# Weights of one expert per layer in a room of their own, and the routing stretch ahead of the expert loop in another order

## The chip, the cores and the metric

One core of one Trainium2 chip runs the kernel. The metric is the device time of one execution in microseconds; runs of the kernel before gave 1191.54, 1192.55 and 1193.91, median 1192.55.

## The reference, cut to what matters

One step of a two-layer encoder over 320 rows of 1024 values (256 of a prompt, 64 of a sample). Layer 0 is an RWKV-7 mixer and a mixture of experts, layer 1 windowed attention and a mixture of experts. The change lies in the mixture, which is computed once in each layer:

```python
lg = t @ wg                                # 4 groups; the best one is gi, its softmax gp
le = (t @ we).reshape(S, 4, 8)[gi]         # 8 experts of that group
tv, ti = top_k(softmax(le), 2)             # the two best of the 8
cw = one_hot(gi * 8 + ti) * (tv / sum(tv) * gp)
gu = einsum('sd,edf->sef', t, w_gu)        # 32 experts, w_gu 1024 x 512 each
hid = silu(gu[..., :256]) * gu[..., 256:] * cw
return einsum('sef,efd->sd', hid, w_down)  # w_down 256 x 1024 each
```

All is float32.

## The kernel before, in words

Every engine's program is written out by hand; each of the functions called `moe(l)` is one engine's share of the mixture in layer `l`. `Engine.wait` waits on a semaphore count of the engine that made a thing, `settle` waits for the engine's own last instruction, and `Banks.open` gives TensorE the next of eight PSUM banks and waits until what lay there has been read.

**Routing, ahead of the loop.** VectorE norms and modulates the rows into `hT`. TensorE makes the router's logits, and turns `hT` into rows of tokens (`htok`, three tiles of 128, 128 and 64 tokens, two halves each), which ScalarE copies out of PSUM (L1505). From the logits VectorE finds the group and the two experts in a chain of small operations (L1894 to L1943); in its middle it needs two Exps of ScalarE ("route exp", L1510 to L1513), which before stand behind all six row copies. ScalarE then rounds the rows to `hpart[:, 0]` ("htok high", L1518), and GpSimd subtracts that from the rows to get `hpart[:, 1]` ("htok low", `rows_split`, L685). The mask of chosen experts goes to TensorE, which counts ranks (L1090); VectorE turns them into places and into the matrices `pick`, for each of two halves of the 640 sorted places (L1957). `keep_busy(n)` is n multiplications into a bank that nobody reads.

**The gather.** TensorE multiplies the rows' high and low parts by `pick` (L1107): two halves of places, eight chunks of the model's width, three tiles, two parts, 96 in all, in groups of four banks that are opened together. ScalarE copies the even chunks to `xall`, VectorE the odd ones.

**The loop.** Eight steps of four experts, 64 places each; step k has the experts 4k to 4k+3, weights in four slots of `ring` (4096 words of gate-up, 2048 of down). TensorE per step: `gate_up(k, 0)`, `scatter(k-1)`, `hid_turn(k, 0)`, `slots_turn`, `gate_up(k, 1)`, `down(k, 0)`, `hid_turn(k, 1)`, `weights(k+1)`, `down(k, 1)`. Each `down` has two halves of 512 columns; ScalarE copies a half out rounded, VectorE subtracts what is left (`remainder`), and the next step's scatter uses both. `hid_turned` (L2016) is VectorE's copy of the turned hidden rows, which `down` waits for.

**SyncE** issues the weights. In `again` it waits until a slot's half has been used (`gu_half`, `gu_made`, `down_made`) and loads the next step's expert there; seven such rounds follow the first four experts, which are loaded before the loop. Where the routing needs more than 64 places for an expert, the eight steps are run again.

## Time and profile before

| | us |
|---|---|
| median of the runs | 1192.55 |
| the profiled execution | 1190.82 |
| its span, first to last instruction | 1188.8 |
| TensorE busy | 1060.0 (89%) |
| VectorE busy | 526.6 (44%) |
| ScalarE busy | 310.4 (26%) |
| GpSimd busy | 35.5 (3%) |
| mean granted TensorE clock | 0.962 of full |
| HBM read | 293.77 MB |

Busy times are sums over the whole span, in which stages with different limits follow each other: the routing and loop of layer 0 lie at 436 to 716 us, those of layer 1 at 889 to 1169. A row of a timeline is a run of like instructions: where it starts, the busy time of all, how many (x), and in brackets how long the engine had been idle and for whom.

### The profile page before, as it was taken

To read this page: it belongs to the slowest core of one execution; us is meant where nothing else is said; L and a number is where in the kernel's file an instruction comes from. 1 tells how busy PE (TensorE), PEld (TensorE's weight loads), DVE (VectorE), ACT (ScalarE), POOL (GpSimd) and SP (SyncE) were. 2 spreads that over 40 slices of the span, in tenths; PEclk is the share of its full clock that TensorE was granted. 3 is DMA by queue.
4 is the path that set the end of the run, shared out by engine and by line. 5 is a ranking of instruction groups with operands and counts; after the bars stand their busy time and mean duration, and the time that the engine had idled before them with its cause. 6 is when DMAs were issued, how large, how long until landed. Compare 5 with 4: busy or idle time off the path is not lost.

```text
span 1188.8 us, 21649 instructions
## 1 busy us (share of the span) xinstructions
PE 1060.0 (89%) x8705; PEld 632.0 (53%) x8705; DVE 526.6 (44%) x1384; ACT 310.4 (26%) x589; POOL 35.5 (3%) x43
## 2 busy tenths in 40 slices
PE   5479998999885996899999999899896999999996
PEld 3136665788882545544444446556673644444444
DVE  2540448667445047244444335134348344344335
ACT  2112231122221014322322212143314332222212
POOL 2000000000000002000000000000002000000001
PEclk9689999999998998999999999999998999999999
DMA  8731330762409681399999997455540199999991
GB/s 232 236 141 71 101 111 22 255 232 74 145 7 361 266 351 43 151 421 422 422 421 422 422 357 290 148 220 192 234 186 28 47 423 422 422 422 422 422 388 45
DMA packets 55233, 297.09 MB, mean 250 GB/s; under 512 B 7028, under 2 KB 8408, under 8 KB 23416
## 3 DMA queue, kind: packets, MB, share of 16 engines
q1 hardware_dynamic: 53072, 290.18, 61.7%
q0 software_dynamic: 1888, 5.79, 2.0%
q8 instruction: 57, 0.93, 0.3%
q14 instruction: 16, 0.13, 0.0%
q10 hardware_dynamic: 200, 0.06, 0.0%
HBM read 293.77 MB, written 2.24 MB: 249 GB/s over the span
## 4 chain that ended last, share of the span: by engine, by line
PE 71%; DMA 14%; DVE 10%; ACT 2%; issue 2%; SPq 1%; POOL 0%; DVEq 0%; ACTq 0%; POOLq 0%
PE bank L806 16%; PE bank L1144 16%; DMA ring<-in_moe_w_gu 9%; PE bank L930 8%; PE bank L1170 7%; PE bank L1184 5%; DVE work L1641 4%; DMA ring<-in_ada_w 4%; PE bank L744 3%; PE bank L1107 2%; PE bank L942 2%; PE bank L795 1%; ACT work L1373 1%; PE bank L1313 1%; DVE ring L1641 1%
## 5 line engine op out<-in xcount | busy, mean ns | idle before, releaser
L1144 PE MATMUL bank<-ring,work 128*64 128x512 f32 x1024 | 230.6, 602 | 7.7 <-DMA ring<-in_moe_w_gu 7.6
L806 PE MATMUL bank<-work,ring 128*128 128x320 f32 x768 | 219.9, 444 | 9.1 <-DMA ring<-in_rw_w_rkv 6.9
L806 PEld LDWEIGHTS bank<-work,ring 128*128 128x128 f32 x768 | 146.6, 194 | 83.8 <-issue 20.1
L1144 PEld LDWEIGHTS bank<-ring,work 128*64 128x64 f32 x1024 | 75.6, 138 | 146.6 <-issue 145.0
L1170 PE MATMUL bank<-ring,work 128*64 128x512 f32 x512 | 116.1, 595 | 7.7 <-DVE work L2018 7.7
L1373 ACT ACTIVATE work<-bank 128x320 f32<-128x320 f32 (+6 forms) x112 | 56.5, 541 | 223.5 <-PE bank L930 47.5
L2012 DVE SCALAR_TENSOR_TENSOR work<-work,small,bank 128x256 f32<-128x256 f32 x32 | 21.8, 680 | 194.3 <-ACT work L1543 111.5
L1184 PEld LDWEIGHTS bank<-parts_rounded 128*128 128x128 f32 x512 | 75.2, 188 | 15.0 <-issue 11.4
L1184 PE MATMUL bank<-parts_rounded 128*128 128x320 f32 x512 | 81.3, 315 | 0.1
L2031 DVE SCALAR_TENSOR_TENSOR x_res<-bank,mod,x_res 128x256 f32<-128x256 f32 (+1 forms) x256 | 75.8, 377 | 0.0
L1170 PEld LDWEIGHTS bank<-ring,work 128*64 128x64 f32 x512 | 35.9, 137 | 72.9 <-issue 72.9
L2024 DVE TENSOR_TENSOR parts_rounded<-bank,parts_rounded 128x512 fp32r<-128x512 f32 x64 | 44.1, 689 | 62.0 <-ACT parts_rounded L1554 62.0
L930 PEld LDWEIGHTS bank<-ring 64*64 64x64 f32 x1920 | 62.9, 135 | 9.7 <-issue 7.7
L930 PE MATMUL bank<-ring 64*64 64x64 f32 x1920 | 65.2, 219 | 1.8 <-issue 1.0
L1373 ACT ACTIVATE ring<-bank 128x512 f32<-128x512 f32 (+3 forms) x63 | 35.3, 561 | 119.8 <-PE bank L930 58.2
L1554 ACT ACTIVATE parts_rounded<-bank 128x512 fp32r<-128x512 f32 x64 | 38.2, 597 | 70.6 <-PE bank L1170 70.6
L744 PE MATMUL bank<-ring,cs 128*32 128x512 f32 x320 | 42.6, 628 | 11.4 <-DMA ring<-in_ada_w 10.3
L1647 DVE SCALAR_TENSOR_TENSOR work<-work,vec 128x320 f32<-128x320 f32 x48 | 22.6, 546 | 52.8 <-PE bank L806 47.7
L1538 ACT COPY work<-work 128x512 f32 x64 | 39.4, 625 | 14.5 <-issue 14.5
L1641 DVE TENSOR_TENSOR work<-work 128x320 f32<-128x320 f32 (+8 forms) x66 | 40.4, 626 | 1.8
L1373 ACT ACTIVATE work<-x_res 128x640 f32<-128x640 f32 x20 | 14.8, 738 | 83.9 <-DVE x_res L1647 49.2
L786 PE MATMUL bank<-const 128*128 128x320 f32 x108 | 35.1, 479 | 0.0
(241 smaller groups left out, 1145.3 us busy)
## 6 DMA issues: line engine op xcount, KB each, us to landing
ring<-in_moe_w_gu SPq DMA_DIRECT2D x128, 1024.0 KB, 16.3
ring<-in_moe_w_down SPq DMA_DIRECT2D x64, 1024.0 KB, 17.4
ring<-in_ada_w SPq DMA_DIRECT2D x32, 1024.0 KB, 5.7
ring<-in_rw_w_rkv SPq DMA_DIRECT2D x6, 2048.0 KB, 7.8
ring<-in_ada_w SPq DMA_DIRECT2D x4, 2048.0 KB, 29.0
work<-in_kv_ada_w SPq DMA_DIRECT2D x8, 1024.0 KB, 8.3
work<-in_ada_w SPq DMA_DIRECT2D x8, 1024.0 KB, 8.4
ring<-in_rw_w_o SPq DMA_DIRECT2D x2, 2048.0 KB, 11.0
```

Of the source, the lines that this page charges most:

```text
L744: ins = mm(pb[32 * n:32 * n + 32, :], cs[:, c, :], w[:, 512 * n:512 * n + 512], c == 0, c == C - 1, tile_position=(0, 32 * n))
L806: ins = mm(pb[:, 0:T], w512(s)[:, c, 128 * (m % 4):128 * (m % 4) + 128], src[:, c, :], c == 0, c == C - 1)
L930: ins = mm(pb[r, cols], l[r], m[r], k == 0, k == len(terms) - 1)
L1144: ins = mm(ps[3 + 4 * u][64 * v:64 * v + 64, :], xe[:, u, c, 64 * v:64 * v + 64], w512(2 * u + v)[:, c, :], c == 0, c == C - 1)
L1170: ins = mm(ps[4 + n][64 * v:64 * v + 64, :], hidT[:, u, f, 64 * v:64 * v + 64], w[:, D * f + 512 * n:D * f + 512 * n + 512], f == 0, f == 1)
L1184: ins = mm(pb[:, 0:T], dpart[:, u, n, P * c:P * c + P], selT[:, u, :], u == 0 and n == 0, u == 1 and n == 1)
L1373: ac.did(eng.activation(out, in_, f, **kw), *keys)
L1538: eng.copy(xe[:, u, :, 64 * v:64 * v + 64], xall[:, :, bass.ds(at, SLOTS)]).then_inc(S["xe_ready"], 1)
L1554: eng.activation(dpart[:, u, 0, 512 * n:512 * n + 512], ps[4 + n][:, :], ACT.Copy).then_inc(S["hi_ready"], 1)
L1641: op(eng.tensor_tensor(out, a, b, o_), *keys)
L2024: eng.tensor_tensor(dpart[:, u, 1, a], ps[4 + n][:, :], dfull[:, u, 0, a], ALU.subtract).then_inc(S["lo_ready"], 1)
L2031: ins = eng.scalar_tensor_tensor(x[:, c, t0:t0 + n], ps[(6, 1, 2)[c % 3]][:, t0:t0 + n], mod[:, l, r, 40 + c:40 + c + 1], x[:, c, t0:t0 + ...
```

## The change

- Expert 4 gets a room of its own: gate-up in `work` behind `xe` (six of its eight chunks) and in the room of the mixer's state (two), down in a new tile `fifth_down`. The room that GpSimd's transfer descriptors have is cut to 8192 bytes a partition. SyncE loads all three pieces (`fifth`) ahead of the loop: in layer 0 once the modulation `EARLY + 1` has been turned, in layer 1 once the rows are turned. Step 1 uses them; slot 0 gets expert 8 in the first round and nothing in the second.
- The low parts are subtracted by VectorE, between the picks of the two halves, behind `posn` and the rank's maximum, which move there too, as does the turned modulation of layer 0. GpSimd keeps a memset.
- ScalarE runs an Exp on a constant ahead of the logits, and the two Exps of the routing stand between the row copies of the second and the third tile.
- In the gather each bank is opened at its own chunk; the first half of places goes in groups of seven chunks and one, the second in four and four. ScalarE copies all chunks of the first half, the even ones of the second. The fillers before the gather change in number and place.
- `hid_turn(k, 1)` stands between the halves of `down(k, 0)`, and VectorE copies it ahead of the first remainder.

```diff
+            def fifth(l):
+                rows_ = i["moe_w_gu"][l, 4].rearrange("(p c) n -> p c n", p=P)
+                eng.dma_start(fifth_gu[0], rows_[:, 0:6]).then_inc(moe_sems[l]["fifth_in"], 16)
+                eng.dma_start(fifth_gu[1], rows_[:, 6:8]).then_inc(moe_sems[l]["fifth_in"], 16)
+                eng.dma_start(fifth_dn[:, :].rearrange("p (f n) -> p f n", f=2),
...
                     middle_loads(range(MSTEPS + 13, MSTEPS + 16))
+                    sp.wait("modT", EARLY + 1)
+                else:
+                    sp.wait("htok", l, 2, 1)
+                fifth(l)
...
-                with eng.Fori(0, EXP // 4 - 1) as k:
-                    again(2 * k + 1, 4 * k + 2, 4 * k + 4)
+                BESIDE_FIFTH = ((1, 1), (0, 4), (2, 2), (3, 3))
+                AFTER_FIFTH = ((1, 1), (2, 2), (3, 3))
+                again(1, 2, 4, BESIDE_FIFTH)
+                again(3, 6, 8, AFTER_FIFTH)
+                with eng.Fori(0, EXP // 4 - 3) as k:
+                    again(2 * k + 5, 4 * k + 10, 4 * k + 12)
...
-            rows_split(0)
...
+                keep_busy(5 if l else 2)
                 if l == 0:
                     mod_turn(EARLY + 1)
-                keep_busy(6 if l else 5)
+                    keep_busy(1)
                 for hf in range(2):
-                    for c4 in (range(0, 4), range(4, C)):
-                        pbs = [bank.open("rows", l, c, hf) for c in c4]
+                    for cc in (((0, 1, 2, 3, 4, 5, 6), (7,)) if hf == 0 else ((0, 1, 2, 3), (4, 5, 6, 7))):
+                        pbs = {}
                         for part in range(2):
-                            for c, pb in zip(c4, pbs):
+                            for c in cc:
+                                if part == 0:
+                                    pbs[c] = bank.open("rows", l, c, hf)
+                                pb = pbs[c]
...
-                    down(k, 0)
+                    down(k, 0, n0, by_fifth, (0,))
                     hid_turn(k, 1)
+                    down(k, 0, n0, by_fifth, (1,))
                     if not last:
                         weights(k + 1, e + 4)
-                    down(k, 1)
+                    down(k, 1, n0, by_fifth)
...
+                act(small[:, 15:16], cst("ones")[:, 0:1], ACT.Exp)
                 act(lgT[0:36, :], pk("logits", l)[0:36, 0:T], ACT.Copy, ("read", "logits", l), ("logits ready", l))
...
                 for j, (t0, k) in enumerate(TILES):
+                    if j == 2:
+                        ac.wait("group max", l)
+                        ac.wait("top2", l)
+                        act(rt[:, 6:9, 0:4], rt[:, 3:6, 0:4], ACT.Exp)
+                        act(rt[:, 36, 0:3], rt[:, 35, 0:3], ACT.Exp, ("route exp", l))
...
                 for hf in range(2):
-                    for c in range(0, C, 2):
+                    for c in range(0, C, 1 + hf):
...
+                    if hf == 0:
+                        tt_(posn[:, :, :], rank, msk[:, :, :], M)
+                        op(eng.tensor_reduce(small[:, 0:1], pb[:, 96:96 + EXP], AX.X, ALU.max), ("read", "rank", l))
+                        if l == 0:
+                            late_turned(EARLY + 1)
+                        for j in range(3):
+                            ve.wait("htok high", l, j)
+                            tt_(hpart[:, 1, j, :], htok[:, 1, j, :], hpart[:, 0, j, :].bitcast(F32), ALU.subtract,
+                                ("htok low", l, j))
...
                     hidden(k, 1)
+                    hid_turned(k, 1)
                     remainder(k, 0, 0)
-                    hid_turned(k, 1)
                     remainder(k, 0, 1)
...
-        nc = bacc.Bacc("TRN2", target_bir_lowering=False, num_devices=1)
+        nc = bacc.Bacc("TRN2", target_bir_lowering=False, num_devices=1, dynamic_dma_scratch_size=8192)
```

## Rows read from the trace of the kernel before

**Rows 1.** The page, part 2: GB/s in 40 equal slices of the span.

```profile
GB/s 232 236 141 71 101 111 22 255 232 74 145 7 361 266 351 43 151 421 422 422 421 422 422 357 290 148 220 192 234 186 28 47 423 422 422 422 422 422 388 45
```

**Rows 2.** Chain of waits, 480 to 700: start, us, what.

```profile
525.62 7.02 PE bank L1144 x32
...
630.53 25.18 DMA ring<-in_moe_w_gu
```

**Rows 3.** Timeline of VectorE, 436 to 500: start, busy us, line, tiles, count [idle before].

```profile
437.61 2.89 DVE L1641 TENSOR_TENSOR work<-x_res,rstd 128x960 f32<-128x960 f32 x2
...
454.30 0.17 DVE L1914 TENSOR_REDUCE work<-work 128x3 f32<-128x12 f32 x1 [2.06 <-ACT work L1373]
...
454.98 7.53 DVE L1641 TENSOR_TENSOR work<-work 128x3 f32<-128x3 f32 x7
...
465.44 0.98 DVE L1644 TENSOR_SCALAR pick_rounded<-work 128x320 fp32r<-128x320 f32 x3
466.45 1.48 DVE L1647 SCALAR_TENSOR_TENSOR pick_rounded<-work,pick_rounded 128x320 fp32r<-128x320 f32 x3
```

**Rows 4.** Timeline of GpSimd, 425 to 500.

```profile
455.43 6.96 POOL L690 TENSOR_TENSOR parts_rounded<-work,parts_rounded 128x1024 fp32r<-128x1024 f32 x3 [19.54 <-ACT parts_rounded L1373]
```

**Rows 5.** Timeline of ScalarE, 436 to 500.

```profile
446.30 0.43 ACT L1373 ACTIVATE work<-bank 36x320 f32<-36x320 f32 x1 [4.92 <-PE bank L1066]
446.96 5.62 ACT L1373 ACTIVATE work<-bank 128x512 f32<-128x512 f32 x6 [0.22 <-PE bank L1079]
452.59 1.28 ACT L1373 ACT_TABLE_LOAD   x1
...
470.76 0.44 ACT L1373 ACTIVATE work<-bank 128x320 f32<-128x320 f32 x1 [13.10 <-PE bank L1107]
```

**Rows 6.** Timeline of TensorE, 436 to 500.

```profile
462.87 0.34 PE L1090 MATMUL bank<-work 128*128 128x32 bf16 x6 [8.82 <-DVE work L1935]
...
468.12 14.85 PE L1107 MATMUL bank<-pick_rounded,parts_rounded 128*128 128x320 f32 x96
...
487.42 8.78 PE L1144 MATMUL bank<-ring,work 128*64 128x512 f32 x32
```

**Rows 7.** Timeline of VectorE, 885 to 960.

```profile
907.50 0.17 DVE L1914 TENSOR_REDUCE work<-work 128x3 f32<-128x12 f32 x1 [1.96 <-ACT work L1373]
...
908.19 7.53 DVE L1641 TENSOR_TENSOR work<-work 128x3 f32<-128x3 f32 x7
...
958.80 0.67 DVE L2012 SCALAR_TENSOR_TENSOR work<-work,small,bank 128x256 f32<-128x256 f32 x1 [5.35 <-ACT work L1550]
```

**Rows 8.** TensorE's waits, 486 to 716: total us, times, longest.

```profile
PE bank L1170 <- DVE work L2018: 3.9, 8, 0.7
PE bank L1144 <- DMA ring<-in_moe_w_gu: 3.8, 4, 1.3
```

**Rows 9.** Timeline of TensorE, 485 to 520.

```profile
508.58 0.44 PE L1153 MATMUL bank<-const,work 128*128 128x128 f32 x2
...
509.61 3.65 PE L1170 MATMUL bank<-ring,work 128*64 128x512 f32 x16 [0.46 <-DVE work L2018]
```

**Rows 10.** Windows: us, busy PE, PEld, DVE, ACT, POOL, then PEclk, DMA share, GB/s.

```profile
490.00:495.00 5.00, 5.00 (x22) 1.86 (x20) 0.00 (x0) 0.00 (x0) 0.00 (x0) 0.88 0.20 41
...
700.00:705.00 5.00, 5.00 (x26) 1.51 (x22) 1.37 (x2) 0.98 (x2) 0.00 (x0) 1.00 0.72 298
```

**Rows 11.** Timeline of all engines, 1165 to 1189.

```profile
1180.56 2.73 POOL L656 DMA_DIRECT2D out<-work  x5 [0.54 <-DVE work L2153]
```

**Rows 12.** Windows, columns as in rows 10.

```profile
460.00:462.00 2.00, 0.00 (x0) 0.00 (x0) 2.00 (x2) 0.00 (x0) 2.00 (x2) 0.50 0.00 0
...
468.00:470.00 2.00, 2.00 (x14) 1.84 (x14) 1.96 (x6) 0.00 (x0) 0.00 (x0) 1.00 0.00 0
...
488.00:489.00 1.00, 1.00 (x6) 0.45 (x4) 0.12 (x1) 1.00 (x1) 0.00 (x0) 0.50 0.00 0
```

**Rows 13.** Timeline of TensorE, 880 to 960.

```profile
951.25 7.09 PE L1144 MATMUL bank<-ring,work 128*64 128x512 f32 x32
```

More of the change, by code:

```diff
@@ L599, in moe_loads @@
                     with eng.Fori(0, extra) as p:
-                        with eng.Fori(0, EXP // 4) as k:
-                            again(16 * p + 2 * k + 15, 32 * p + 4 * k + 30, 4 * k)
+                        again(16 * p + 15, 32 * p + 30, 0)
+                        again(16 * p + 17, 32 * p + 34, 4, BESIDE_FIFTH)
+                        again(16 * p + 19, 32 * p + 38, 8, AFTER_FIFTH)
+                        with eng.Fori(0, EXP // 4 - 3) as k:
+                            again(16 * p + 2 * k + 21, 32 * p + 4 * k + 42, 4 * k + 12)
                 return extra
@@ L683, in cleared @@
                 pl.did(eng.memset(htok[64:128, 1, 2, :], 0.0), ("htok padded", l))
-            def rows_split(l):
-                pl.settle()
-                for j in range(3):
-                    pl.wait("htok high", l, j)
-                    pl.did(eng.tensor_tensor(hpart[:, 1, j, :], htok[:, 1, j, :], hpart[:, 0, j, :].bitcast(F32), ALU.subtract),
-                           ("htok low", l, j))
             pl.wait("shift row")
@@ L717, in _ @@
             cleared(1)
-            rows_split(1)
             for hf in range(2):
@@ L1135, in slots_turn, with gu_of, landed, gate_up @@
                         ins.then_inc(S["selT_made"], 1)
-                def gate_up(k, u):
+                def gu_of(s, c, by_fifth):
+                    if s == 0 and by_fifth:
+                        return fifth_gu[c // 6][:, c % 6, :]
+                    return w512(s)[:, c, :]
+                def landed(kind, part, k, u, n0, by_fifth):
+                    if u == 0:
+                        if by_fifth:
+                            eng.wait_ge(S["fifth_in"], 48)
+                        else:
+                            eng.wait_ge(S[f"{kind}_in0{part}"], 16 * n0 + 16)
+                    for s in ((1,) if u == 0 else (2, 3)):
+                        eng.wait_ge(S[f"{kind}_in{s}{part}"], 16 * k + 16)
+                def gate_up(k, u, n0, by_fifth):
                     eng.wait_ge(S["xe_ready"], 4 * k + 2 * u + 2)
@@ L1140, in gate_up @@
                         if c % 4 == 0:
[L1141 to L1142 removed]
+                            landed("gu", "ab"[c // 4], k, u, n0, by_fifth)
                         for v in range(2):
                             ins = mm(ps[3 + 4 * u][64 * v:64 * v + 64, :], xe[:, u, c, 64 * v:64 * v + 64],
[L1145 removed]
+                                     gu_of(2 * u + v, c, by_fifth), c == 0, c == C - 1)
                         if c == 3:
@@ L1155, in hid_turn, with down @@
                     ins.then_inc(S["hT_made"], 1)
-                def down(k, u):
+                def down(k, u, n0, by_fifth, halves=(0, 1)):
                     eng.wait_ge(S["hT_ready"], 2 * k + u + 1)
@@ L1160, in down @@
                         eng.wait_ge(S["selT_ready"], 2 * k + 2)
-                    for v in range(2):
-                        eng.wait_ge(S[f"dn_in{2 * u + v}"], 16 * k + 16)
-                    for n in range(2):
+                    landed("dn", "", k, u, n0, by_fifth)
+                    for n in halves:
                         if u == 1:
@@ L1168, in down @@
                                 s = 2 * u + v
-                                w = ring[:, s * SLOT + 4096:(s + 1) * SLOT]
+                                w = fifth_dn if s == 0 and by_fifth else ring[:, s * SLOT + 4096:(s + 1) * SLOT]
                                 ins = mm(ps[4 + n][64 * v:64 * v + 64, :], hidT[:, u, f, 64 * v:64 * v + 64],
@@ L1186, in scatter, with experts @@
                         ins.then_inc(S["y_made"], 1)
-                def experts(k, e, first, last):
-                    gate_up(k, 0)
+                def experts(k, e, n0, first, last, by_fifth=False):
+                    gate_up(k, 0, n0, by_fifth)
                     if not first:
@@ L1509, in moe @@
                             ("read", "htok", l, j, hf))
-                ac.wait("group max", l)
-                ac.wait("top2", l)
-                act(rt[:, 6:9, 0:4], rt[:, 3:6, 0:4], ACT.Exp)
-                act(rt[:, 36, 0:3], rt[:, 35, 0:3], ACT.Exp, ("route exp", l))
                 ac.settle()
@@ L1964, in moe @@
                             ("picked", l, hf, j))
-                tt_(posn[:, :, :], rank, msk[:, :, :], M)
-                op(eng.tensor_reduce(small[:, 0:1], pb[:, 96:96 + EXP], AX.X, ALU.max), ("read", "rank", l))
+                    if hf == 0:
[7 more added lines that the diff above has]
+                                ("htok low", l, j))
                 ve.settle()
@@ L1977, in moe @@
                 if l == 0:
-                    late_turned(EARLY + 1)
                     ve.wait("mod used", C * MIDDLE - 1)
                 op(eng.memset(xall[:, :, ROWS:RP], 0.0))
-                for hf in range(2):
+                for hf in (1,):
                     for c in range(1, C, 2):
```

42 lines of the change are left out of this document (23 added, 19 removed).

## The prediction, as put on record before the result

> **What bounds the kernel now.** I read the page's rows of slices first, then the chain of waits, then TensorE, VectorE, ScalarE and GpSimd in the two stretches ahead of the expert loops, then the loops. The bandwidth row shows the two loops as plateaus of about 422 GB/s and next to nothing in the slice ahead of each (43 GB/s in slice 16, 28 and 47 in slices 31 and 32) [rows 1]. The chain runs through TensorE in the loop's steps, and in the last two steps through one piece of 25 us each of `ring<-in_moe_w_gu` (the first of the two stands in the rows): there the weight stream decides [rows 2]. One step takes 27.4 us of TensorE. Its four experts are 12.58 MB (4 x 3 x 1.049 MB), which at 421.6 GB/s take 29.8 us. TensorE starts with the first four experts loaded, so it loses its lead by 2.4 us a step and waits at the end: 3.8 us in four waits, beside 3.9 us in eight waits for VectorE's copy of the turned hidden rows [rows 8].
>
> Ahead of the loop VectorE decides. In layer 0 it idles 2.06 us for ScalarE's Exps, and then seven tiny operations take 7.53 us [rows 3]; the operation before them takes 0.17. Just then GpSimd runs its three subtractions, 6.96 us from 455.43 to 462.39 [rows 4], and VectorE's seven end at 462.51. Layer 1 repeats it: 1.96 idle, 7.53 for seven [rows 7]. TensorE starts the rank 0.1 us after the mask, following 8.82 us of idling, and the gather 0.2 us after the first half's picks (466.45 + 1.48 = 467.93) [rows 3, 6]. What comes off VectorE here comes off the end.
>
> **The change, part by part.**
>
> *Low parts to VectorE, ahead of the loop.* With no GpSimd arithmetic beside them I price the seven operations at 0.2 us each, 1.4 instead of 7.5: 6.1 us off each layer. The bounds are 0 (they were slow for another reason) and 6.9 (all that GpSimd was busy). Three subtractions come to VectorE. No row has a 128x1024 one there; the nearest is two tensor-tensor operations of 960 and 1600 elements in 2.89 us, 1.13 ns an element, hence 1.16 each and 3.5 in all; GpSimd's 2.32 each, 7.0 in all, is the upper end. I take 3.5, the same engine and operation. They stand between the two halves' picks, behind a product and a maximum (0.4 us) and in layer 0 the turned modulation (0.3), so the last low part is there about 4.2 us after the first picks in layer 0 and 3.9 in layer 1.
>
> *Order of the gather.* The first half now runs seven chunks' high parts, 21 multiplications, before it needs a low one. At 14.85 us for 96 [rows 6] that is 0.155 each, 3.2 us. Two of three tiles of chunk 0's low part (0.3 us) can go before the last: TensorE stands for 0.7 us in layer 0 and 0.4 in layer 1. This is the subtractions' only cost on the path; with no cover it would be all 3.5. The second half's picks (2.5 us, as the first half's from 465.44 to 467.93) now end 6.7 us after the first half's, while TensorE comes to them at 8 us. Each bank is waited for alone: with seven chunks open the rank's bank is needed again, and its last reading was moved ahead. ScalarE copies all eight first-half chunks, 0.44 us each [rows 5] against a new chunk every 0.46; if that cover failed, it costs four copies, 1.8 us.
>
> *Exps between row copies.* The early Exp puts the table load (1.28 us) into ScalarE's idle 4.92 us ahead of the logits [rows 5]. Four of six row copies end at 446.96 + 4 x 0.94 = 450.7; the Exps then wait for the second maximum, about 451.6, and take 0.3. VectorE gets there at 452.3, so its wait goes: 2.0 us in either layer (bounds 0 and 2.06). Behind the Exps stand two row copies and three high parts: they end at 456.8, three us before the gather wants them. TensorE's fillers fall from 5 to 3 and from 6 to 5, nothing on the path.
>
> Sum ahead of the loop: layer 0 2.0 + 6.1 - 0.7 = 7.4; layer 1 2.0 + 6.1 - 0.4 = 7.7; together 15.1 us. Late next is the gather itself and then the unchanged tail (last copies, passes, selection).
>
> *Expert 4's own home.* 3.15 MB leave each loop's stream: 7.46 us at 421.6 GB/s. They are loaded before, in layer 0 from about 458 us (SyncE waits for the turned modulation, which comes a copy and a turn after ScalarE's high parts at 456.8), in layer 1 earlier, behind the row turns, and both times in the slices that move little [rows 1]: 7.5 us and a landing, done by 468, with the loop at 480. Three issues are added to SyncE's queue, ahead of the reloads, which wait for the loop anyway. Without that cover the 7.46 us stay in the stream.
>
> The stream now runs from 494.5 (41 GB/s over 490 to 495 is half a us of flow) to 703.5 (298 of 421.6 over 700 to 705) [rows 10]: 209 us, just 28 experts. So it never idles, and 27 experts would save all 7.46. But the second batch now has only three experts. The first batch ends 29.8 us after the start, at 524.3 on the old axis, slot 1's two halves at 529.3. The next pieces need slots 2 and 3, free at the middle of step 1's second block, 525.62 + 3.5 [rows 2], 0.5 earlier by the edit below. At the loop's start release to flow took 2.7 us (487.42 + 4.4 to 494.5) [rows 6, 10]. So the stream idles until 531.3, 2.0 us: I take 7.46 - 2.0, 5.45 with the roundings (bounds 0 and 7.46).
>
> *Turn between down halves.* The turn and the weights take 0.5 us, then come 0.46 us of waiting [rows 9]; with the turn earlier that wait goes, 3.9 us per layer. The added order holds the second half of `down` until the second hidden rows are there: they end at 958.80 + 0.67 = 959.47 [rows 7], while the first half, 1.8 us long, runs from the block's end at 951.25 + 7.09 = 958.3 [rows 13] to 960.1: 0.6 us of room. VectorE's remainder falls behind the turned copy (0.4 us), still ahead of its reader.
>
> TensorE alone would thus gain 3.8 + 3.9 = 7.7 us per loop, the stream 5.45; the later one decides: 5.45, twice 10.9. The turn's edit shows hardly at all: it only lets TensorE reach the stream sooner.
>
> *Descriptor room halved.* Only GpSimd's own transfers could notice. Its last five issues take 2.73 us [rows 11]; bounds 0 and 2.7, I take 0, as all its other issues stand beside long waits.
>
> Sum: 15.1 + 10.9 = 26.0 us. The profiled execution took 1190.8 us (its span 1188.8), so 1164.8; the median is 1.7 above it: **1166.5 us**.
>
> **Rivals.** (A) *The stream saves nothing*: the room opened in batch two closes as idle time, or expert 4 lands late. For it: release to flow takes 2.7 us, and the third pair of pieces is tight. Against: 5 us of pieces would have to be late. The loops then keep their end: gain 15.1, 1177.5 us.
> (B) *VectorE takes over GpSimd's slowness*: 2.32 us per subtraction. The last low part comes 7.7 us after the picks, TensorE stands 4.2 us instead of 0.7, and the second half's picks come 2.2 later than needed; about 4.5 us a layer: gain 17, 1175.5. Against: VectorE's own rate.
> (C) *VectorE was not slowed by GpSimd*: 12.2 us stay: 1178.7. Against: both stretches end within 0.2 us of each other.
> (D) *The clock, slower than before.* TensorE's granted clock was 0.50 at 460 to 462 after the long idling and 1.00 at 468 to 470 [rows 12], and again 0.50 at 488 to 489 after the loop's short idle pieces, where a block takes 8.78 us instead of 7.0 [rows 2, 6, 12]. The new stretch has short idle pieces instead of the long one: about 0.7 us ahead of the rank (454.05 to 454.7), and more of them between fewer fillers until the picks at 459.8. If both gathers ran at 1.2 GHz throughout, each costs its 14.85 us once more, 29.7: 3.7 slower than before, 1196.2. It decides only where nearly all of both gathers is low. Against: in the old kernel the clock came back between 462 and 468, on fillers alone, and the gather was run at 2.4 GHz. One low stretch as at 488 costs 1.8 us a layer, 1170.1, still the forecast.
> The Trainium skill's "TensorE: Matmul & The Clock Gate", section "HAM oscillation — how this bites in real kernels", says that a kernel whose TensorE waits between its groups of matmuls can fall to the half clock again and again. By that rule alone this change would trade one long fall for several; the rows at 488 agree that short pieces can do it, the gather's do not show it. By it the time would be that of one low stretch a layer.
> The held second half of `down` costs 16 times what the hidden rows come too late; with 0.6 us of room I give it no case of its own.
>
> **How the numbers follow.** Forecast (gain 20 to 32): 0.78. A 0.07, B 0.06, C 0.02, D 0.04; still more (the whole 7.46 per loop) 0.03. The likeliest case by itself spans 1160 to 1172.5; reaching to B, the range is 1160 to 1176 and leaves A, C, D and most of the rest of the larger gain out, about 0.15. Faster or slower counts from 0.2%, 2.4 us: faster 0.93, same 0.03, slower 0.04.
>
> **What will show it.** No arithmetic on GpSimd; the seven operations near 1.4 us; no VectorE idle ahead of the sum of Exps; the gather starting some 8 us earlier in each layer, with a stand of under 1 us after its 21st multiplication. In the loops: no 0.46 us wait at `down`, a dip in the stream's bandwidth some 40 us after the loop's start, waits for gate-up weights left only in the last step, and loops 5 to 6 us shorter. The forecast fails if a loop is as long as before, if the three subtractions take over 2 us each, or if the granted clock is 0.5 through a gather.

## The result, and the profile after

The changed kernel takes 1157.28 us (median of four runs, 1154.9 to 1158.4) beside 1193.23 of the kernel before: a ratio of 0.9695, interval 0.9669 to 0.9721. The gain is 35.9 us where 26.0 were forecast; the time lies 2.7 us under the low end of the range. The direction and the places of the gain were as forecast, its size in the loops was not.

The profiled execution took 1154.9 us (span 1153.1; the one before 1190.8 and 1188.8). I cut both spans at the first mean-square matmul ahead of the mixture, at the loop's first gate-up block and at the first matmul behind the loop:

| us | before | after | gain | forecast |
|---|---|---|---|---|
| ahead of the loop, layer 0 | 57.71 | 50.00 | 7.7 | 7.4 |
| ahead of the loop, layer 1 | 56.34 | 47.46 | 8.9 | 7.7 |
| loop, layer 0 | 227.58 | 219.02 | 8.6 | 5.45 |
| loop, layer 1 | 227.53 | 219.47 | 8.1 | 5.45 |
| all that the change doesn't touch | 619.6 | 617.2 | 2.5 | 0 |
| span | 1188.8 | 1153.1 | 35.7 | 26.0 |

Of the 9.7 us too little, 5.7 lie in the loops, 1.5 ahead of them and 2.5 in stages that both kernels have in common.

VectorE ahead of the loop of layer 0 and, from 887.91 on, of layer 1 (timeline: start, busy us, line, tiles, count, idle before):

```profile
447.26 0.23 DVE L1908 COPY work<-bank 128x72 f32<-128x72 f32 x1 [2.07 <-PE bank L1088]
...
451.85 0.17 DVE L1948 TENSOR_REDUCE work<-work 128x3 f32<-128x12 f32 x1
...
452.53 1.25 DVE L1675 TENSOR_TENSOR work<-work 128x3 f32<-128x3 f32 x7
...
457.73 1.48 DVE L1681 SCALAR_TENSOR_TENSOR pick_rounded<-work,pick_rounded 128x320 fp32r<-128x320 f32 x3
...
460.19 0.27 DVE L1675 TENSOR_TENSOR mod<-bank,vec 128x16 f32<-128x16 f32 x2 [0.72 <-PE bank L768]
460.38 3.49 DVE L1675 TENSOR_TENSOR parts_rounded<-work,parts_rounded 128x1024 fp32r<-128x1024 f32 x3
...
887.91 1.25 DVE L1675 TENSOR_TENSOR work<-work 128x3 f32<-128x3 f32 x7
...
894.77 3.49 DVE L1675 TENSOR_TENSOR parts_rounded<-work,parts_rounded 128x1024 fp32r<-128x1024 f32 x3
```

The sum of Exps (L1948) has no idle time in front of it any more, where [rows 3] had 2.06 us. The seven tiny operations take 1.25 us instead of 7.53, and the three subtractions 3.49.

TensorE in the same two stretches, to the loops' first blocks, and below them one window in layer 0 (from 457 to 460; the last three figures are the granted clock as a share of full speed, the DMA share and GB/s):

```profile
456.80 2.50 PE L800 MATMUL bank<-const 128*128 128x320 f32 x4 [2.26 <-ACT work L1405]
...
460.35 14.55 PE L1125 MATMUL bank<-pick_rounded,parts_rounded 128*128 128x320 f32 x96
...
478.05 0.23 PE L1144 MATMUL bank<-work 128*128 128x6 bf16 x3 [1.00 <-DVE work L2035]
478.94 0.23 PE L1144 MATMUL bank<-work 128*128 128x6 bf16 x3 [0.66 <-DVE work L2035]
479.24 7.09 PE L1175 MATMUL bank<-ring,work 128*64 128x512 f32 x32
...
893.81 4.24 PE L1125 MATMUL bank<-pick_rounded,parts_rounded 128*128 128x320 f32 x23 [1.10 <-DVE pick_rounded L1681]
898.31 10.98 PE L1125 MATMUL bank<-pick_rounded,parts_rounded 128*128 128x320 f32 x73 [0.26 <-DVE parts_rounded L1675]
...
912.93 0.23 PE L1144 MATMUL bank<-work 128*128 128x6 bf16 x3 [0.67 <-DVE work L2035]
913.33 7.09 PE L1175 MATMUL bank<-ring,work 128*64 128x512 f32 x32 [0.17 <-issue]
...
457.00:460.00 3.00, 3.00 (x9) 2.11 (x10) 2.44 (x8) 0.00 (x0) 0.00 (x0) 0.50 0.00 0
```

In layer 1 the gather stands 0.26 us after 23 multiplications, for the last low part; in layer 0 it doesn't stand, because it starts late: it is queued behind fillers that waited until 456.80 for ScalarE's copy of the modulation rows, and that then ran, with the turned modulation, at half clock (0.50 from 457 to 460). The loop's first block takes 7.09 us in both layers; before it took 8.78 [rows 6].

The loop of layer 0: TensorE's waits from 478 to 699 and, in the last three lines, from 912 to 1134 (total us, times, longest); behind them the stream in windows.

```profile
PE bank L1144 <- DVE work L2035: 1.7, 2, 1.0
PE bank L1184 <- DVE work L2052: 1.3, 1, 1.3
...
PE bank L1184 <- DVE work L2052: 1.3, 1, 1.3
PE bank L1144 <- DVE work L2035: 1.3, 2, 0.7
PE bank L1175 <- DMA ring<-in_moe_w_gu: 0.5, 1, 0.5
```

```profile
480.00:485.00 5.00, 5.00 (x26) 1.77 (x24) 0.00 (x0) 1.07 (x1) 0.00 (x0) 1.00 0.20 43
...
515.00:520.00 5.00, 5.00 (x30) 1.94 (x30) 3.08 (x17) 0.77 (x2) 0.00 (x0) 1.00 0.88 364
520.00:525.00 5.00, 5.00 (x26) 1.57 (x24) 1.07 (x3) 0.98 (x2) 0.00 (x0) 1.00 0.97 369
...
685.00:690.00 5.00, 4.96 (x24) 1.44 (x22) 1.70 (x3) 1.41 (x3) 0.00 (x0) 1.00 0.54 223
```

The four waits for gate-up weights and the eight for the turned hidden rows of [rows 8] are gone; one wait of 0.5 us for weights is left, in layer 1. Counted as if it always ran at the full rate, the stream flows from 484.5 to 687.65 (the first and the last window hold half a us and 2.65 us of such flow) with a dip from 515 to 525, where 57.6 and 52.6 GB/s of 421.6 are missing, 1.3 us. In all it takes 203.1 us for 27 experts, which need 201.5 at 421.6 GB/s: 1.6 us of idling. It starts 5.25 us after the loop's first block; before it was 7.1 (487.42 to 494.5).

### The profile page after: what moved, and what is told of

The parts are those of the page before. It is cut to its first block, busy times and chain, and to the rows that moved or that the text cites. A ratio compares the mean times of both kernels' runs of the same rounds, so it can differ in the third digit from the quotient of the medians.

```text
span 1153.1 us, 21524 instructions
## 1 busy us (share of the span) xinstructions
PE 1056.8 (92%) x8699; PEld 626.1 (54%) x8699; DVE 517.8 (45%) x1382; ACT 312.3 (27%) x599; POOL 21.6 (2%) x37
## 3 DMA queue, kind: packets, MB, share of 16 engines
HBM read 293.77 MB, written 2.24 MB: 257 GB/s over the span
## 4 chain that ended last, share of the span: by engine, by line
PE 78%; DVE 10%; DMA 8%; ACT 2%; issue 1%; SPq 0%; ACTq 0%; POOL 0%; DVEq 0%; POOLq 0%
PE bank L1175 18%; PE bank L820 16%; PE bank L1200 9%; PE bank L944 9%; PE bank L1214 7%; DMA ring<-in_ada_w 4%; DVE work L1675 4%; PE bank L758 3%; PE bank L1125 2%; DMA ring<-in_moe_w_gu 2%; PE bank L956 2%; PE bank L809 2%; PE bank L1345 1%; DVE ring L1675 1%; PE bank L1297 1%
## 5 line engine op out<-in xcount | busy, mean ns | idle before, releaser
L820 PEld LDWEIGHTS bank<-work,ring 128*128 128x128 f32 x768 | 146.5, 194 | 84.1 <-issue 20.3
L1175 PEld LDWEIGHTS bank<-ring,work 128*64 128x64 f32 x992 | 72.2, 137 | 128.8 <-issue 127.5
L1405 ACT ACTIVATE work<-bank 128x320 f32<-128x320 f32 (+6 forms) x120 | 59.6, 533 | 204.9 <-PE bank L944 49.3
L1214 PEld LDWEIGHTS bank<-parts_rounded 128*128 128x128 f32 x512 | 75.2, 188 | 15.1 <-issue 11.4
L1200 PEld LDWEIGHTS bank<-ring,work 128*64 128x64 f32 x496 | 33.9, 136 | 55.7 <-issue 48.8
L758 PE MATMUL bank<-ring,cs 128*32 128x512 f32 x320 | 42.7, 630 | 11.5 <-DMA ring<-in_ada_w 10.4
L1584 ACT ACTIVATE work<-bank 128x256 f32<-128x256 f32 x16 | 6.2, 384 | 101.8 <-PE bank L1175 101.8
L1675 DVE TENSOR_TENSOR work<-const_phase,bank 128x320 f32<-128x320 f32 x10 | 4.9, 487 | 62.7 <-PE bank L1283 51.1
```

The costliest lines, as they stand in the source:

```text
L758: ins = mm(pb[32 * n:32 * n + 32, :], cs[:, c, :], w[:, 512 * n:512 * n + 512], c == 0, c == C - 1, tile_position=(0, 32 * n))
L820: ins = mm(pb[:, 0:T], w512(s)[:, c, 128 * (m % 4):128 * (m % 4) + 128], src[:, c, :], c == 0, c == C - 1)
L1175: ins = mm(ps[3 + 4 * u][64 * v:64 * v + 64, :], xe[:, u, c, 64 * v:64 * v + 64], gu_of(2 * u + v, c, by_fifth), c == 0, c == C - 1)
L1200: ins = mm(ps[4 + n][64 * v:64 * v + 64, :], hidT[:, u, f, 64 * v:64 * v + 64], w[:, D * f + 512 * n:D * f + 512 * n + 512], f == 0, f == 1)
L1214: ins = mm(pb[:, 0:T], dpart[:, u, n, P * c:P * c + P], selT[:, u, :], u == 0 and n == 0, u == 1 and n == 1)
L1405: ac.did(eng.activation(out, in_, f, **kw), *keys)
```

## The experiments

Each is the changed kernel with one part put back, unless it says otherwise. Ratios are to the kernel before, which was run beside it; stage times, layers 0 and 1, are cut as above. The changed kernel again: ratio 0.971 (0.9687 to 0.9733), 1159.57 us; stages 50.06 and 47.44, loops 219.55 and 219.78.

> The changed kernel once more, unchanged. Theory 1 (the change itself keeps TensorE's clock up ahead of the loops): again no stretch at the lower clock at either loop's start, the first gate-up block 7.1 us, 1155 to 1158. Theory 2 (where the clock falls is the luck of an execution, and the first profile was lucky): one or both first blocks take 8.8 us, or low stretches show elsewhere in the attention, each 1.4 to 1.8 us; the span then is 1155 to 1158 instead of 1153.

It repeats within 0.6 us in every stage of the change, and both first blocks took 7.09 us again. That is theory 1's case, but for layer 0 the runs below don't bear it out. Its attention stage, which no edit touches, took 165.0 us, in the first profile 167.6, before the change 169.2, and over all profiles 165.0 to 169.5.

**No home for expert 4.**

```diff
-                    sp.wait("modT", EARLY + 1)
-                else:
-                    sp.wait("htok", l, 2, 1)
-                fifth(l)
...
-                again(1, 2, 4, BESIDE_FIFTH)
-                again(3, 6, 8, AFTER_FIFTH)
-                with eng.Fori(0, EXP // 4 - 3) as k:
-                    again(2 * k + 5, 4 * k + 10, 4 * k + 12)
+                with eng.Fori(0, EXP // 4 - 1) as k:
+                    again(2 * k + 1, 4 * k + 2, 4 * k + 4)
```

> The changed kernel, with expert 4 loaded through the ring again (28 experts in the stream). Theory 1 (without the home the stream decides again, as before): both loops wait for gate-up weights at the end, each about 6.5 us longer than the 219.2 and 219.6 us now, 13 in all: ratio to before about 0.980, some 1170. Rival (the prediction's term): 5.45 a loop, 10.9 in all, 0.979 to 0.978. Rival (TensorE decides either way, the home buys nothing): as the changed kernel, 0.970.

1172.21 us, 0.9822 (0.9795 to 0.9849); loops 225.56 and 225.43, 6.5 and 6.0 longer, with first blocks of 7.09 us. TensorE's waits, both layers, and the stretch in which the changed kernel dips:

```profile
PE bank L1166 <- DMA ring<-in_moe_w_gu: 11.0, 10, 1.3
```

```profile
515.00:520.00 5.00, 5.00 (x30) 1.89 (x29) 3.01 (x16) 0.77 (x2) 0.00 (x0) 1.00 1.01 415
520.00:525.00 5.00, 5.00 (x26) 1.63 (x24) 1.14 (x3) 0.98 (x2) 0.00 (x0) 1.00 1.02 424
```

Ten waits for weights are back, 11.0 us, and the dip is gone: it belongs to the home, as the prediction said. Theory 1's 6.5 holds; the prediction's 5.45 is too little.

**The low parts back on GpSimd.**

```diff
-                        for j in range(3):
-                            ve.wait("htok high", l, j)
-                            tt_(hpart[:, 1, j, :], htok[:, 1, j, :], hpart[:, 0, j, :].bitcast(F32), ALU.subtract,
-                                ("htok low", l, j))
...
+                for j in range(3):
+                    pl.wait("htok high", l, j)
+                    pl.did(eng.tensor_tensor(hpart[:, 1, j, :], htok[:, 1, j, :], hpart[:, 0, j, :].bitcast(F32), ALU.subtract),
+                           ("htok low", l, j))
```

> The changed kernel, with the three subtractions of the low parts on GpSimd again. Theory 1 (GpSimd's subtractions hold up VectorE's operations with two inputs from SBUF): VectorE's small operations behind the first subtraction stand still until GpSimd is done, the gather starts 5 to 6 us later in each layer, ratio about 0.979 (11 us). Rival (with the Exps early most of that chain is through before GpSimd starts): 2 us a layer, 0.973. Rival (VectorE was slow for another reason): no slower than the changed kernel, 0.970.

1175.82 us, 0.9837 (0.9812 to 0.9862). VectorE and, in the last line, GpSimd in layer 0:

```profile
456.64 0.23 DVE L1918 COPY work<-bank 128x72 f32<-128x72 f32 x1 [2.38 <-PE bank L1098]
...
464.18 2.25 DVE L1985 CAST work<-work 128x96 bf16<-128x96 f32 x1
466.46 2.32 DVE L1685 TENSOR_TENSOR work<-work 128x96 bf16<-128x96 f32 x1
468.70 0.21 DVE L1989 TENSOR_TENSOR_SCAN work<-const,bank 128x32 f32<-128x32 f32 x1
468.95 0.26 DVE L1685 TENSOR_TENSOR work<-bank,work 128x96 f32<-128x96 f32 x1
469.24 1.86 DVE L1685 TENSOR_TENSOR work<-work 128x96 f32<-128x96 f32 x1
...
472.79 1.48 DVE L1691 SCALAR_TENSOR_TENSOR pick_rounded<-work,pick_rounded 128x320 fp32r<-128x320 f32 x3
```

```profile
463.89 7.10 POOL L714 TENSOR_TENSOR parts_rounded<-work,parts_rounded 128x1024 fp32r<-128x1024 f32 x3 [19.40 <-ACT parts_rounded L1415]
```

GpSimd's three subtractions run from 463.89 to 470.99. With the Exps moved they meet other operations of VectorE than before, and hold these: a cast and two tensor-tensor operations of 0.21, 0.26 and 0.26 us take 2.25, 2.32 and 1.86, 5.7 us more, and from VectorE's first copy of the logits to the end of the first half's picks it is 17.63 us instead of 11.95, the same 5.7. The seven operations of [rows 3], one by one, show the same: four took 0.16 to 0.18 us, and three, from 455.58, 457.86 and 460.12, took 2.24, 2.34 and 2.39, each begun within 0.15 us of a GpSimd subtraction (455.43, 457.74, 460.04). So three were held for about one subtraction each, not all of them a little. The two operations in between that have an operand in `bank` (PSUM) were not held (0.21 and 0.26 us). The Trainium skill's "SBUF — State Buffer", section "Who interferes with whom", says that VectorE and GpSimd share a pair of ports under an exclusive lock, that a VectorE operation with two inputs in SBUF contends for it with a GpSimd operation that reads SBUF, and that the loser stops fully; the rows agree (0.26 us with one input in PSUM, 2.32 with both in SBUF; the cast it counts among the operations that can take the pair). The stages grow by 5.2 and 7.7 us; in layer 1 the gather then also ran partly at 1.2 GHz (17.45 us instead of some 15), which no theory had, and in layer 0 the loop's first block took 8.79 us. Both rivals, 2 us and another cause, fall.

**The turn behind both halves of `down`.**

```diff
-                    down(k, 0, n0, by_fifth, (0,))
+                    down(k, 0, n0, by_fifth)
                     hid_turn(k, 1)
-                    down(k, 0, n0, by_fifth, (1,))
...
-                    hid_turned(k, 1)
                     remainder(k, 0, 0)
+                    hid_turned(k, 1)
                     remainder(k, 0, 1)
```

> The changed kernel, with the turn of the second hidden rows behind both halves of down again. Theory 1 (the loops are now bound by TensorE): every step 0.27 us longer, the wait of 0.46 us is back, 2.2 to 2.7 us a loop, 5 in all: ratio about 0.974. Rival (the stream bounds the loops, as predicted): the step's loss is taken out of waits that exist anyway, under 1 us in all: 0.970.

1161.27 us, 0.9715 (0.9691 to 0.9738), not apart from the changed kernel run beside it; the loops show it, 221.14 and 221.20, 2.1 and 1.7 longer than in the first profile of the changed kernel and 1.6 and 1.4 longer than in the second. That is more than the rival's 1 us in all, and less than theory 1's 2.2 to 2.7 a loop. The chain of waits (start, us, what) here, and then the same stretch of the changed kernel:

```profile
493.62 7.02 PE bank L1175 x32
500.64 3.43 PE bank L1200 x16
504.07 0.38 PE bank L1184 x2
504.45 0.02 issue
504.48 0.44 DVE work L2057
504.91 0.12 issue
505.03 3.65 PE bank L1200 x16
...
521.04 7.02 PE bank L1175 x32
```

```profile
488.32 7.02 PE bank L1175 x32
495.34 1.72 PE bank L1200 x8
497.42 1.87 PE bank L1200 x8
499.53 3.58 PE bank L1200 x16
...
515.47 7.02 PE bank L1175 x32
```

A step is 27.42 us with the old order and 27.15 with the new: the edit is worth 0.27 a step, not 0.46. The wait goes, but the turn and the weights stay on the path: the turn takes 0.36 us between the halves of the first `down` and the weights 0.24 us ahead of the second, where both with the wait took 0.96.

**The Exps behind all row copies**, without the early one.

```diff
-                act(small[:, 15:16], cst("ones")[:, 0:1], ACT.Exp)
...
-                    if j == 2:
-                        ac.wait("group max", l)
-                        ac.wait("top2", l)
-                        act(rt[:, 6:9, 0:4], rt[:, 3:6, 0:4], ACT.Exp)
-                        act(rt[:, 36, 0:3], rt[:, 35, 0:3], ACT.Exp, ("route exp", l))
...
                             ("read", "htok", l, j, hf))
+                ac.wait("group max", l)
+                ac.wait("top2", l)
+                act(rt[:, 6:9, 0:4], rt[:, 3:6, 0:4], ACT.Exp)
+                act(rt[:, 36, 0:3], rt[:, 35, 0:3], ACT.Exp, ("route exp", l))
```

> The changed kernel, with the two Exps of the routing behind all row copies again and no early Exp. Theory 1 (the table load and the two last copies stand on VectorE's path): VectorE waits about 2 us again ahead of the sum of Exps in each layer, the gathers start 2 us later, 4 us in all, ratio about 0.974. Rival (TensorE's fillers and ScalarE's high parts end as late anyway, in layer 0 the turned modulation sets the gather's start): 2 us in all, 0.972.

1162.81 us, 0.9761 (0.9737 to 0.9785). Stages 50.04 and 49.38: 1.9 us in layer 1, and nothing in layer 0, where the fillers and the turned modulation set the gather's start; this is the rival's case. The ratio is above both theories', and two other things lie in it: layer 0's loop took 220.72, 1.2 us and more above the changed kernel's, with a first block of 8.78 us again (the clock, below), and the attention stage, which no edit touches, took 169.5.

**Gather in groups of four, opened together, odd chunks on VectorE in both halves.**

```diff
-                    for cc in (((0, 1, 2, 3, 4, 5, 6), (7,)) if hf == 0 else ((0, 1, 2, 3), (4, 5, 6, 7))):
-                        pbs = {}
+                    for cc in ((0, 1, 2, 3), (4, 5, 6, 7)):
+                        pbs = {c: bank.open("rows", l, c, hf) for c in cc}
...
-                    for c in range(0, C, 1 + hf):
+                    for c in range(0, C, 2):
```

> The changed kernel, with the gather in groups of four banks opened together in both halves and the odd chunks copied by VectorE in both. Theory 1: 12 high multiplications (1.9 us) no longer cover the low parts, TensorE stands some 2 us in either layer instead of under 1, and VectorE's copies of the first half stand ahead of the loop's start; 2 to 3 us in all, ratio 0.973. Rival (VectorE's low parts come early enough either way, since in layer 0 the gather starts late): under 1 us, 0.971.

1162.95 us, 0.9747 (0.9723 to 0.9771). Stages 51.48 and 48.75, 1.5 and 1.3 longer, 2.8 us in all, as theory 1 has it, though TensorE stands for the low parts only 0.7 us in layer 0 and 1.3 in layer 1; and one first block of 8.75 us, in layer 0.

**The home alone** (the last four put back together).

> Of the change the home of expert 4 alone (with the halved descriptor room, and fillers, posn and the turned modulation where the change has them); low parts on GpSimd, Exps, gather in groups of four and the turn as before. Theory 1 (TensorE then decides its loops at 221.2 us with a fast first block, 222.9 with a slow one): each loop 4.7 to 6.3 us shorter, 9 to 12 in all, ratio 0.991. Rival (the home saves its whole 7.46 us of stream): 15 in all, 0.9875. Rival (the home pays only with the faster gather): under 5, 0.996.

1179.64 us, 0.9871 (0.984 to 0.9902). The ratio looks like the rival's, the loops decide: 221.13 and 221.12, theory 1's 221.2, with no wait for weights in either layer and eight waits in each for the turned hidden rows (3.8 us). So 221.1 is what TensorE needs alone with the old order of the turn and fast first blocks. Both first blocks took 7.09 us, without any edit aimed at them, which is part of the 6.4 us a loop.

**The kernel before, and the changed one, with half of each reloaded `down`**: both leave out the second half of every `down` that is reloaded in the loop, which takes the stream out of the way.

```diff
-                            moe_dn(l, 2 * u + v, e + 2 * u + v)
+                            moe_dn_half(l, 2 * u + v, e + 2 * u + v)
```

> The kernel before, with every reload of down weights in the loops cut to its first half (each expert's second half is left as the slot had it): the stream carries 2.6 MB per expert instead of 3.15, 24.9 us per step, under TensorE's 27.4. Theory 1 (the stream costs the loops 4.7 us each, waits and restarts): no wait for gate-up weights, each loop 4.7 us shorter, 9.4 in all, ratio 0.992. Rival (the stream's price is its whole lag behind TensorE, as the forecast's 5.45 or more): 11 or more, 0.990.

> The changed kernel, with every reload of down weights in the loops cut to its first half, as in the run on the kernel before: the stream is then well ahead. Theory 1 (the changed loops are as long as TensorE's own work): nothing to gain but the 0.5 to 1.5 us of waits for gate-up weights that two executions showed: 0 to 1.5 us under the changed kernel, each loop 219 to 219.5 us. Rival (the stream still decides the loops, as the prediction put it): 2 us or more a loop, 4 in all.

Before: 1182.87 us, 0.9921 (0.9892 to 0.9949), loops 222.81 (first block 8.79) and 221.19 (7.09). Changed: 1159.28, 0.971 (0.9683 to 0.9737), loops 220.36 (8.79) and 218.64 (7.09). Without the stream the change still gains 2.5 us a loop, the turn's; with it the changed loop stands 0.4 and 0.8 us above its 218.65. So it is TensorE that decides the changed loop, and the stream but for these 0.4 and 0.8 us no longer does.

**Fillers ahead of the loop**: the kernel before with six instead of four, the changed one with none.

```diff
-                keep_busy(4)
+                keep_busy(6)
                 pe.wait("passes", l)
```

> The kernel before with six fillers instead of four behind the gather, which close most of TensorE's 1.1 us of idling ahead of the loop. Theory 1 (that idling is why the clock is low in the first gate-up block): the block takes 7.1 us instead of 8.8 in both layers, the weight stream starts 1.7 us earlier, 3.4 us less in all, ratio 0.997. Theory 2 (the fall comes from the long idling 25 us earlier or from luck): the blocks still take 8.8 us in one or both layers, ratio 1.000.

> The changed kernel without the four fillers between gather and loop, so that TensorE idles 2.3 us longer ahead of both loops. Theory 1 (idling there decides whether the first gate-up block runs at 1.2 GHz): both blocks 8.8 us instead of 7.1, and the weight stream starts 1.7 us later, 3.4 us in all over the changed kernel, loops 220.8 to 221.5 us each. Rival (the fall is luck, whatever idles there): blocks 7.1 us in one or both layers, as the changed kernel within 1 us.

Before with six: 1190.83 us, 0.9977 (0.9958 to 0.9995), both first blocks 7.09, loops 226.39 and 225.81. Changed with none: 1164.35, 0.9756 (0.9729 to 0.9784), loops 221.72 and 220.78. TensorE ahead of the first block in the one (layer 0), and in the other (layer 0, with a window that holds the beginning of its first block, columns as above):

```profile
490.95 0.23 PE L1126 MATMUL bank<-work 128*128 128x6 bf16 x3
491.84 0.23 PE L1126 MATMUL bank<-work 128*128 128x6 bf16 x3 [0.66 <-DVE work L1995]
492.14 7.09 PE L1144 MATMUL bank<-ring,work 128*64 128x512 f32 x32
```

```profile
482.10 0.24 PE L1143 MATMUL bank<-work 128*128 128x6 bf16 x3 [3.15 <-DVE work L2034]
482.99 0.24 PE L1143 MATMUL bank<-work 128*128 128x6 bf16 x3 [0.65 <-DVE work L2034]
483.28 9.46 PE L1174 MATMUL bank<-ring,work 128*64 128x512 f32 x32
...
482.00:486.00 4.00, 3.20 (x14) 1.21 (x16) 1.57 (x10) 3.10 (x5) 0.00 (x0) 0.50 0.00 0
```

With none, the loops are 2.7 and 1.3 us longer than in the first profile of the changed kernel, 4.0 where theory 1 said 3.4. With six, they are 1.2 and 1.7 shorter than in the kernel before, but layer 1's stage ahead of the loop is 1.3 longer. So the 8.8 us of the first block are the half clock after TensorE's idling ahead of it. Over all profiles: with six fillers, and 0.7 us of idling or less, no block of four was slow; with none, both were; with the four of the kernel before or the changed one, seven of the fourteen blocks behind 1.4 to 1.8 us of idling, and none of the eight in layer 1 of the changed kernel and its variants, behind 1.4 us in three pieces. The sum of idling doesn't tell these apart: the kernel with the low parts on GpSimd had 1.4 us in both layers, and behind it 8.79 us in layer 0 and 7.09 in layer 1. In between it is the execution that decides: the changed kernel and the one with the old Exps have the same 1.00 and 0.66 us there in layer 0, and 7.09 and 8.78 behind them. The Trainium skill's "TensorE: Matmul & The Clock Gate", section "HAM oscillation — how this bites in real kernels", cited in the prediction, tells of a kernel in which TensorE's wait brings the clock down before every group of matmuls; the traces agree that a wait can do so, but here equal waits were followed by 8.78 us in one execution and 7.09 in another.

**A version made from this**: the changed kernel, six fillers ahead of the loop, none ahead of the turned modulation in layer 0, and the third tile's low parts last in the group of seven chunks.

```diff
-                keep_busy(5 if l else 2)
+                if l:
+                    keep_busy(5)
...
+                        late = (2,) if hf == 0 and len(cc) == 7 else ()
+                        turns = [(0, c, j) for c in cc for j in range(3)]
+                        turns += [(1, c, j) for c in cc for j in range(3) if j not in late]
+                        turns += [(1, c, j) for c in cc for j in late]
...
-                keep_busy(4)
+                keep_busy(6)
                 pe.wait("passes", l)
```

> The changed kernel with three edits: no fillers ahead of the turned modulation in layer 0, in the first seven chunks of the gather the third tile's low parts after the other two tiles' of all chunks, six fillers instead of four ahead of the loop. Theory 1 (in layer 0 the fillers put the gather 1.1 us behind its picks; TensorE stands up to 0.7 us for the last low part; a fall of the clock at the loop's start costs 1.7 us where it happens): 0.8 + 0.7 + 0.4 to 1.0 us, some 2 in all under the changed kernel. Rival (the gather's end is set by ScalarE's seven copies in a row, and the lost fillers let the clock fall in the gather): no gain or 1 to 2 us lost.

1158.63 us, 0.9719 (0.9695 to 0.9744), six runs: no difference to the changed kernel that can be measured. Its stages are 49.0 and 46.92, 1.0 and 0.5 shorter, its loops 219.72 and 218.99; what it gains is less than what one execution differs from the next by. The rival's fear came true in part: without the fillers layer 0's gather began at half clock (0.50 from 460 to 462) and took 15.43 us instead of 14.55.

## Why the prediction was wrong, by its steps

*Low parts to VectorE.* Right: 1.25 us for seven (1.4), 3.49 for three (3.5), 6.3 us off VectorE.

*Exps.* The wait went as said. By itself the edit is worth 1.9 us in layer 1 and nothing in layer 0, where something else was late next: the prediction wrote "TensorE's fillers fall from 5 to 3 and from 6 to 5, nothing on the path", and in layer 0 they stand behind a copy of ScalarE that ends at 456.75, so that the gather starts 1.1 us behind the picks instead of 0.2. The clock has a part in it: TensorE had idled 2.26 us for that copy, and the fillers and the turned modulation behind it ran at 0.50. So the idle pieces that the clock rival expected up to the picks did bring a low stretch here, ahead of the gather and not through it. The version above got 1.0 us back.

*Order of the gather.* A stand of 0.26 us in layer 1 (0.4) and none in layer 0 (0.7); ScalarE's seven copies run without a gap, the second half's picks are there in time. In layer 1 the old gather began at 921.87, 0.7 us behind its picks (921.15), held by fillers (in layer 0 as well: a filler starts at 468.09, the gather at 468.12); the new one begins at 893.81, 0.8 us ahead of the picks' end at 894.59, as its first multiplication needs only the first tile's pick. The forecast tied the gather to the end of the picks and left both out; they came on top. The sum ahead of the loop, 16.6 for 15.1, missed little, partly by luck: two omissions of opposite sign met.

*The home.* Loaded in time in both layers, and the stream's idle time stood where it was forecast, 1.6 us long instead of 2.0. The step that failed is the start of the stream. The prediction took the old start, "from 494.5", 7.1 us after the loop's first block, and with it an "unchanged tail" ahead of the loop. That start holds a first block of 8.78 us, at half clock for its first part, and the prediction had that row in its hands [rows 6, 12]; it weighed only whether more stretches would fall, and put none of its chance on this one going away. With 7.09 us the first slots come free 1.7 us sooner, in both loops. Two runs show what this is worth. The kernel before with six fillers, whose blocks run at full clock, has loops 1.2 and 1.7 us shorter and nothing else in them changed. The changed kernel without the home, also at full clock, has them 2.0 and 2.1 shorter than the kernel before, the turn's edit included; the home takes off the other 6.5 and 6.0. Beside 5.45 a loop, that is 4.1 us that the forecast's loops didn't have and 1.6 by which it put the home too low: the 5.7. The 1.6 hang on the same row. The prediction took 4.4 us, half of 8.78, as the middle of the block, and so 2.7 us from a slot's release to the flow; but the half clock lies at the block's front, its sixteenth multiplication ends after 5.35 us (3.65 in the changed kernel), and 1.7 us are left (1.6). With 1.7 its own working gives 1.0 us of idling in the stream and not 2.0. In layer 0 the clock's return was luck: of eight profiles with the changed kernel's four fillers, four had that block at half clock in layer 0, and none in layer 1.

The same can be read from the stream. For layer 0 the sum is 1.85 us of earlier start, 7.46 less to load and 1.6 idle, 7.7 instead of 5.45; in layer 1 the stream ends 208.7 us after the loop's start instead of 216.1, 7.4 sooner. That is 4.2 of the 5.7 us. The other 1.5 lie behind the stream's end so counted: from there to the loop's end it is 10.6 us instead of 11.5, and in layer 1 10.8 instead of 11.4. Counted to its last packet instead, the stream of layer 0 ends 209.7 us after the loop's start and not 218.1, sooner by 8.4 of the 8.6 us that the loop gained: here the 0.9 is only how it runs out below its full rate. In layer 1 it is 10.0 us from the last packet to the loop's end before and 9.9 with six fillers, and 9.4 in the changed kernel and in the one without the home, whose loop the stream decides as before: half a us that goes with the turn's edit.

*Turn between halves.* The wait vanished, but was worth 0.27 us a step: 1.4 to 2.1 a loop measured, not 3.9, as the turn and the weights stay on the path without the wait. That cost the forecast nothing only because its rule that the later one decides kept the turn out of the sum. That rule's two sides came out otherwise than forecast: TensorE could gain 8.9 us a loop (227.55 to the 218.65 without the stream: 1.7 of clock, 4.7 of weights awaited and their restarts, 2.5 of the turn), not 7.7, and the stream 7.7 and 7.4, not 5.45. The loop gained 8.6 and 8.1. That "the turn's edit shows hardly at all" is wrong: with the home in, TensorE is the bound and the turn is on the path.

*The rest, 2.5 us.* 1.6 of them lie in the attention stage, which has the same instructions in both kernels. Its time goes with the granted clock: 169.2 us at a mean of 0.97 before, 167.6 at 0.98 in the changed kernel's first profile, 165.0 at 1.00 in its second. The old one has low stretches that the new one lacks (0.61 at 727 to 731 us, 0.62 at 751 to 755), and the new one a longer one (0.51 at 815 to 822, beside 0.50 at 836 to 839). As the same kernel differs from itself by 2.6 us there, I hold it for the draw of the execution, not for a gain; the 33.2 us of the stages that were changed stand at the low end of the ratio's interval, 33.3 to 39.5.

*The descriptor room* cost nothing that shows: the stretch behind the last loop took 20.3 us, before 20.7.

Of the rivals, A needed loops as long as before, B subtractions of 2.32 us, C seven slow operations, D the half clock through the gathers: none is in the trace. But the clock rival had the right mechanism with the wrong sign: the clock changed at a place where short idle pieces decide, and it rose. Among the chances "still more" stood at 0.03, for a loop that saves the whole 7.46; the clock's return belonged beside it. The one trace at hand, with both blocks low, could not price it; the later ones show seven of fourteen such blocks low. The earlier start, 1.85 us in each loop, would have put the low end at 1156.

## What to carry to other kernels

Where a row ahead of a loop runs at half clock after idle pieces of a microsecond, count it as a coin and not as a constant (here seven of fourteen such blocks were low): price the change at either level, and see what starts behind that row, here a weight stream. Where two resources finish close together, work out what each could gain on its own before saying which edit will not show; taking the stream away on both sides (half of each `down`) gave TensorE's own time in two runs. Where two engines' operations are both slow in the same microseconds, look at single rows: here three operations were held whole, and moving the work to the faster of the two engines freed both.

## What the runs showed of the hardware

- The same 1.5 to 1.8 us of idling in pieces ahead of the first block, in three kernels with the old order there, were followed by the half clock in three of six blocks (8.8 us) and by the full one in three (7.09). With two more fillers both blocks of the profile ran at full clock, and the kernel took 2.7 us less (of 1194.21, interval 0.6 to 5).
- A GpSimd subtraction of 128x1024 (2.3 us) held a VectorE operation of 0.2 us for nearly its whole length, a cast as well as a tensor-tensor, and the next subtraction the next operation.
- A stretch that no edit touches, the attention stage, moved between 165.0 and 169.5 us from one execution to the next, with its mean granted clock between 1.00 and 0.97: more than the Exps, the gather's order or the turn are worth.
